# A two-layer mixer step: the samples' state products go from GpSimd to VectorE in quarters, and the first loads are reordered

### What is the reference?

```
# 8 samples x 4 heads = 32 (b,h) pairs, per layer
# mLSTM: C is 64x64, n is 64
m_new = max(lf + m, i)
dec, w = exp(lf + m - m_new), exp(i - m_new)
C = dec * C + w * outer(k, v);   n = dec * n + w * k
num, den = q @ C, q . n
# HGRN2: S is 128x64
S = exp(lf)[:, None] * S + outer(k, v)
o = q @ S
```

### What does the change do?

The state products leave GpSimd, which keeps its `partition_all_reduce` calls, and become 28 pieces of 512 elements per partition on VectorE, at most one after each pair of pages, in samples 3 to 6. The fetch of the states' small operands (with the wait for the state loads) moves from after sample 1 to after sample 2. The mLSTM decay and add become one instruction. At the start, only x and the identity are loaded by the first queue ahead of the weights; ScalarE issues the other constants; TensorE waits for these before the mixer, VectorE squares x before its setup, and GpSimd's iota moves ahead of two memsets.

```diff
@@ sync: first loads
-            for j in range(RUNS):
-                sp.dma_start(pidx[...], page_table ...).then_inc(sem("constants_loaded"), 16)
-            for dst, name in ((cst, "constants"), (gcols, "g_col"), (lbx, "lb_col"), (cbias, "c_bias")):
-                sp.dma_start(dst[:], t[name]).then_inc(sem("constants_loaded"), 16)
+            sp.dma_start(ident, t["constants"][:, K_ID:K_ID + P]).then_inc(sem("x_loaded"), 16)
@@ gpsimd
+            pool.iota(psub[:, :], [[0, 1]], base=0, channel_multiplier=1).then_inc(sem("iota_done"), 1)
             pool.memset(TM[:, :, :], 0.0).then_inc(sem("ones_set"), 1)
             pool.memset(qrb[:, :, :, :], 0.0).then_inc(sem("ones_set"), 1)
-            pool.iota(psub[:, :], [[0, 1]], base=0, channel_multiplier=1).then_inc(sem("iota_done"), 1)
...
                     pool.partition_all_reduce(lmx[:, 1, :], lmx[:, 0, :], P, RMAX).then_inc(sem("latent_max_all"), 1)
-                    if b == 1:
-                        state_d_decay(l)
-                    if b == 2:
-                        state_d_products(l)
-                    if b == 3:
-                        state_c_decay(l)
-                    if b == 4:
-                        state_c_products(l)
@@ scalar
-            act.wait_ge(sem("ones_set"), 4)
-            act.wait_ge(sem("lb_shifted"), 1)
-            act.activation(lbs[:, :, 0:H], lbs[:, :, H:2 * H], ACT.Exp).then_inc(sem("lb_exp"), 1)
+            for dst, name in ((gcols, "g_col"), (lbx, "lb_col"), (cbias, "c_bias")):
+                act.dma_start(dst[:], t[name]).then_inc(sem("constants_loaded"), 16)
+            for j in range(RUNS):
+                act.dma_start(pidx[...], page_table ...).then_inc(sem("constants_loaded"), 16)
+            act.dma_start(cst[:, P:], t["constants"][:, P:]).then_inc(sem("constants_loaded"), 16)
+            act.wait_ge(sem("ones_set"), 2)
             for c in range(KC): ... copy of x_T ...
+            act.wait_ge(sem("lb_shifted"), 1)
+            act.activation(lbs[:, :, 0:H], lbs[:, :, H:2 * H], ACT.Exp).then_inc(sem("lb_exp"), 1)
@@ vector: the loop of the squares of x stands ahead of the wait for iota_done, unchanged itself
+            def state_d_outer(j):
+                r = slice(8 * j, 8 * j + 8)
+                dve.drain()
+                dve.tensor_tensor(OUTER[:, r], rep(kd[:, r], 2, HD), rep(SI[:, X_DI:X_DI + HD], 1, 8), MUL)
+            def state_d_decay(j):
+                r = slice(8 * j, 8 * j + 8)
+                dve.tensor_tensor(STD[:, r], STD[:, r], rep(fd[:, r], 2, HD), MUL)
+            def state_d_add(j):    # drain; STD[:, r] += OUTER[:, r]
+            def state_d_query(j):  # drain; OUTER[:, r] = STD[:, r] * rep(qd[:, r], 2, HD)
+            def state_d_sum(j):
+                v = slice(16 * j, 16 * j + 16)
+                dve.drain()
+                dve.tensor_reduce(red[:, HD + 1 + 16 * j:HD + 17 + 16 * j], OUTER[:, :, v].rearrange("p k v -> p v k"), AX.X, ADD)
+            def state_c_update(l, j):
+                r = slice(8 * j, 8 * j + 8)
+                dve.drain()
+                dve.scalar_tensor_tensor(STC[:, r], STC[:, r], sst[:, 7:8], OUTER[:, r], MUL, ADD)\
+                    .then_inc(sem("states_updated"), 1)
...
+                        if b == 3 and g < 8:
+                            state_d_outer(g // 2)
+                        elif b == 3:
+                            state_d_decay(g // 2 - 4)
+                        if b == 4 and g < 8:
+                            state_d_add(g // 2)
+                        elif b == 4:
+                            state_d_query(g // 2 - 4)
+                        if b == 5 and g < 8:
+                            state_d_sum(g // 2)
+                        elif b == 5 and g == 8:
+                            state_c_scale(l)
+                        elif b == 5 and g < 14:
+                            state_c_outer(g // 2 - 5)
+                        if b == 6 and g < 4:
+                            state_c_update(l, g // 2)
+                        elif b == 6 and g == 4:
+                            state_c_norm()
+                        elif b == 6 and g < 10:
+                            state_c_query(g // 2 - 3)
+                        elif b == 6 and g < 14:
+                            state_c_sum(g // 2 - 5)
+                        elif b == 6:
+                            dve.tensor_reduce(red[:, HD:HD + 1], jq[:, 16:32], AX.X, ADD).then_inc(sem("states_summed"), 1)
...
-                    if b == 1:
+                    if b == 2:
                         dve.wait_ge(sem("state_loaded"), (l + 1) * 16 * 20)
...
-                    if b == 4:
-                        dve.wait_ge(sem("state_d_products"), l + 1)
-                        dve.tensor_reduce(red[:, HD + 1:], OUTER.rearrange("p k v -> p v k"), AX.X, ADD)...
-                    if b == 6:
-                        dve.wait_ge(sem("states_updated"), l + 1)
-                        dve.tensor_reduce(red[:, 0:HD], OUTER[:, 0:16, :].rearrange("p k v -> p v k"), AX.X, ADD)
-                        dve.tensor_reduce(red[:, HD:HD + 1], jq[:, 16:32], AX.X, ADD).then_inc(sem("states_summed"), 1)
@@ tensor
-            pe.wait_ge(sem("constants_loaded"), (RUNS + 4) * 16)
-            pe.wait_ge(sem("x_loaded"), 3 * 16)
+            pe.wait_ge(sem("x_loaded"), 4 * 16)
...
                 norm(l, 1)
+                pe.wait_ge(sem("ones_set"), 4)
+                pe.wait_ge(sem("constants_loaded"), (RUNS + 4) * 16)
```

More of the change, by code:

```diff
@@ L330, in _ @@
             sp.dma_start(xin[0:DEC, 2, :], t["x_sample"].rearrange("b s d -> (b s) d")).then_inc(sem("x_loaded"), 16)
-            for j in range(RUNS):
-                sp.dma_start(pidx[j * PAGES:(j + 1) * PAGES, DEPTH, :], t["page_table"].rearrange("o (b g) -> g (o b)", b=DEC),
-                             allow_slow_non_contiguous=True).then_inc(sem("constants_loaded"), 16)
-            for dst, name in ((cst, "constants"), (gcols, "g_col"), (lbx, "lb_col"), (cbias, "c_bias")):
-                sp.dma_start(dst[:], t[name]).then_inc(sem("constants_loaded"), 16)
+            sp.dma_start(ident, t["constants"][:, K_ID:K_ID + P]).then_inc(sem("x_loaded"), 16)
             def ffn(l, f, n0):
@@ L486, in shift @@
                             .then_inc(sem("window_shifted"), 16)
[L488 to L526, removed]
             pool.wait_ge(sem("page_runs_ready"), 1)
@@ L648, in _ @@
                             .then_inc(sem("window_max_all"), 1)
-                pool.wait_ge(sem("states_updated"), l + 1)
+                pool.wait_ge(sem("states_updated"), (l + 1) * 2)
                 for j in range(4):
@@ L671, in _ @@
             act.preload_act_table_set("natural_log_exp_and_others")
-            act.wait_ge(sem("ones_set"), 4)
-            act.wait_ge(sem("lb_shifted"), 1)
-            act.activation(lbs[:, :, 0:H], lbs[:, :, H:2 * H], ACT.Exp).then_inc(sem("lb_exp"), 1)
+            for dst, name in ((gcols, "g_col"), (lbx, "lb_col"), (cbias, "c_bias")):
+                act.dma_start(dst[:], t[name]).then_inc(sem("constants_loaded"), 16)
+            for j in range(RUNS):
+                act.dma_start(pidx[j * PAGES:(j + 1) * PAGES, DEPTH, :], t["page_table"].rearrange("o (b g) -> g (o b)", b=DEC),
+                               allow_slow_non_contiguous=True).then_inc(sem("constants_loaded"), 16)
+            act.dma_start(cst[:, P:], t["constants"][:, P:]).then_inc(sem("constants_loaded"), 16)
+            act.wait_ge(sem("ones_set"), 2)
             for c in range(KC):
@@ L1051, in _ @@
             dve.memset(sst[:, :], 0.0).then_inc(sem("stream_out"), OUT_CREDIT)
+            for c in range(KC):
+                dve.wait_ge(sem("x_copied"), c + 1)
+                dve.drain()
+                last = dve.tensor_tensor(sqx[:, :], x_T[:, c, :], x_T[:, c, :], MUL)
+                dve.drain()
+                if c < KC - 1:
+                    some = dve.tensor_tensor(ssum[:, :], ssum[:, :], sqx[:, :], ADD)
+                if c == KC - 2:
+                    some.then_inc(sem("squares_ready"), 1)
+            last.then_inc(sem("squares_ready"), 1)
             dve.wait_ge(sem("iota_done"), 1)
@@ L1080, in _ @@
                 dve.tensor_scalar(lbs[:, i, H:2 * H], lbt[:, 0, :], -1.0, 1.0, MUL, ADD)
[L1082 to L1091, removed]
             def norm(l, k):
@@ L1471, in page_sums @@
                     "p k (h d) -> p (k h) d", h=H), AX.X, ADD).then_inc(sem("page_summed"), 2)
+            qd, fd, kd = (jq[:, 32 + 32 * g:64 + 32 * g] for g in range(3))
+            mq, mk = jq[:, 0:16], jq[:, 16:32]
+            def state_d_outer(j):
[5 more added lines that the diff above has]
+                dve.tensor_tensor(STD[:, r], STD[:, r], rep(fd[:, r], 2, HD), MUL)
@@ new lines, in state_d_add @@
+            def state_d_add(j):
+                r = slice(8 * j, 8 * j + 8)
+                dve.drain()
+                dve.tensor_tensor(STD[:, r], STD[:, r], OUTER[:, r], ADD)
```

(43 more changed lines are left out.)

### What does the profiler show before the change?

How to read it: one execution, slowest core, us unless ns; L and a number is a source line. 1 busy time by engine, 2 the same in 40 slices (tenths; PEclk the granted TensorE clock), 3 DMA queues, 4 the chain that set the end, 5 groups by cost and what they waited for, 6 DMA issues and landing times.

```text
span 1772.3 us, 25830 instructions
## 1 busy us (share of the span) xinstructions
PE 1636.3 (92%) x9098; PEld 1322.8 (75%) x9098; DVE 760.0 (43%) x1408; ACT 328.1 (19%) x852; POOL 212.4 (12%) x259
## 2 busy tenths in 40 slices
PE   5999999999877899999979999999988779999998
PEld 3888885767755678888868888766776557788887
DVE  3444212766547644442134441137664666344411
ACT  1000001434544300000000000023345442000000
POOL 2000000231412300000000000003313322000000
PEclk9999999999989899999989999999999889999999
DMA  6877562311534349785468765332217133787652
GB/s 234 284 258 250 135 179 96 118 54 55 180 87 129 124 148 307 244 274 138 135 200 275 238 219 151 119 129 91 72 52 244 55 102 103 236 281 241 207 151 70
DMA packets 234651, 295.18 MB, mean 167 GB/s; under 512 B 10201, under 2 KB 215177, under 8 KB 230825
## 3 DMA queue, kind: packets, MB, share of 16 engines
q1 hardware_dynamic: 225928, 197.93, 36.9%
q0 software_dynamic: 8608, 95.79, 15.6%
HBM read 287.43 MB, written 73.33 MB: 204 GB/s over the span
## 4 chain that ended last, share of the span: by engine, by line
PE 76%; issue 10%; DVE 4%; POOL 3%; ACT 2%; DVEq 2%; POOLq 2%; ACTq 0%; DMA 0%
PE bank L1767 36%; PE bank L1784 18%; PE bank L1807 7%; PE bank L2189 3%; PE bank L2136 2%; PE bank L1813 2%; PE bank L1736 2%; POOLq L631 2%; PE bank L1961 1%; PE bank L1803 1%; PE bank L2023 1%; POOL ring L472 0%; PE bank L1810 0%; PE bank L1911 0%; POOL ring L468 0%
## 5 line engine op out<-in xcount | busy, mean ns | idle before, releaser
L1767 PE MATMUL bank<-h_T,ring 128*128 128x264 f32 x2816 | 636.0, 390 | 15.6 <-DVE h_T L1096 15.6
L1767 PEld LDWEIGHTS bank<-h_T,ring 128*128 128x128 f32 x2816 | 540.5, 192 | 111.4 <-DVE h_T L1096 17.6
L1784 PE MATMUL bank<-act_T,ring 128*128 128x264 f32 x1408 | 313.9, 386 | 0.0
L1784 PEld LDWEIGHTS bank<-act_T,ring 128*128 128x128 f32 x1408 | 267.5, 190 | 45.8
L1103 DVE TENSOR_SCALAR sg<-sg 128x264 f32<-128x264 f32 x88 | 26.2, 298 | 350.0 <-ACT sg L705 350.0
L1105 DVE RECIPROCAL sg<-sg 128x264 f32<-128x264 f32 x88 | 158.7, 1803 | 6.4
L1807 PE MATMUL bank<-ring,h_T 128*128 128x256 f32 (+2 forms) x512 | 155.4, 458 | 3.2 <-DVE h_T L1096 3.2
L2136 PE MATMUL bank<-wuk,TM 128*128 128x288 f32 x512 | 150.2, 440 | 0.0
L705 ACT ACTIVATE sg<-bank 128x264 f32<-128x264 f32 x88 | 34.4, 391 | 614.9 <-PE bank L1767 614.9
L1807 PEld LDWEIGHTS bank<-ring,h_T 128*128 128x128 f32 x512 | 97.1, 194 | 51.5 <-issue 38.4
L1116 DVE SCALAR_TENSOR_TENSOR x_T<-bank,x_T 128x264 f32<-128x264 f32 x32 | 13.8, 433 | 259.3 <-PE bank L1784 259.3
(11 more groups left out here) (412 smaller groups left out, 1449.7 us busy)
## 6 DMA issues: line engine op xcount, KB each, us to landing
ring<-in_w_gate SPq DMA_DIRECT2D x44, 1024.0 KB, 7.4
ring<-in_w_up SPq DMA_DIRECT2D x44, 1024.0 KB, 9.7
ring<-in_w_down SPq DMA_DIRECT2D x64, 704.0 KB, 6.3
out_s_swa_k<-in_cache_swa_k POOLq DMA_DIRECT2D x16, 2047.0 KB, 9.7
out_s_swa_v<-in_cache_swa_v POOLq DMA_DIRECT2D x16, 2047.0 KB, 15.1
ring<-in_w_in SPq DMA_DIRECT2D x16, 1024.0 KB, 6.6
ring<-in_w_in SPq DMA_DIRECT2D x16, 512.0 KB, 4.4
ring<-in_w_out SPq DMA_DIRECT2D x8, 1024.0 KB, 7.6
```

The costliest lines, as they stand in the source:

```text
L1767: last = pe.matmul(bank(2 * q + g, P, NT), w[:, g, c, q * P:(q + 1) * P], h_T[:, c, :], start=(c == 0), stop=(c == KC - 1))
L1784: last = pe.matmul(bank(4 + m % 2, P, NT), w[:, c, :], act_T[:, c, :], start=(c == 0), stop=(c == FT - 1))
```

### What were the times without the change?

| | |
|---|---|
| median of three runs | 1773.7 us |
| profiled execution | 1773.86 us, span 1772.3 us |
| TensorE matmul | 1636.3 us busy (92%) |
| VectorE | 760.0 us (43%) |
| ScalarE | 328.1 us (19%) |
| GpSimd | 212.4 us (12%) |
| mean granted TensorE clock | 0.969 of full |

### What was expected?

The prediction took VectorE as the limit of the four samples, at 15 to 17 us each against TensorE's 13. From 1773.7 it took 9 (head) and 20 (sample stages), giving 1745, plus 1 for state preparation: 1746 us, range 1728 to 1762.

### What happened to the run time?

The edit hardly moved the run time (-0.42%).

The changed kernel takes 1766.8 us (median of 5 runs, 1765.1 to 1768.2) against 1773.7: ratio 0.9958, 95% interval 0.9938 to 0.9977. That is 7 us faster, outside the forecast range of 1728 to 1762 us. The profiled execution took 1767.56 us, its span is 1766.0 us.

The account below looks back on a forecast made before the run.

Parts of the forecast that it names:

- the head: Kernel start: x and the identity first in the queue bring the first normalised tile at 20 to 21 us, gaining about 9 us once.
- the two sample stages: Sample stage of both layers: state products leaving GpSimd save 10 us per layer, 20 in all.
- VectorE becomes the limit: Four samples per layer: VectorE works 15 to 17 us a sample against TensorE's 13; about 64 us instead of 74.
- way to the other side: Samples: drains and products delay page sums, 19.5 us each; late constants eat the start's gain: 1780 us; slower had chance 0.02.
- TensorE's lower clock: Sample stage: TensorE is granted a lower clock after its gaps, and this goes with the change; no separate size.
- The three parts: Layer 0's samples: GpSimd's 7 us turns to the maximum, VectorE's stretched operations (6 to 7 us), TensorE's reduced clock; all go.
- The price of a piece: VectorE, per layer: 22 products and 6 sums of 512 elements at 0.65 to 0.7 us each with the drain, about 19 us.
- a side branch: Kernel start: if the other constants share DMA engines with the weights and come late, the gain is 6 us; no chance given.
- The 1 us for the state preparation: Sample stage: state preparation is no longer hidden after the change and adds 1 us to the kernel.
- moving the wait for the loads gives nothing: Sample stage: waiting for state loads one sample later gains nothing, as VectorE next stands for the first maximum anyway.

### Why was the prediction wrong?

The prediction was 1746 us, 9 from the head and 20 from the two sample stages. The kernel takes 1766.8 us, 7 below the 1773.7 before, and all of the gain is the head's: the new start put alone on the kernel before gave a ratio of 0.9951 (0.9933 to 0.9969), the whole change 0.9958 (0.9938 to 0.9977).

**The main cause: the move from GpSimd to VectorE paid back what it won.** In each layer the state work lies in four of the eight samples. With the products on GpSimd they took 74.1 us in layer 0 and 78.2 in layer 1; with no state products at all, 53.4 in both; with the products on VectorE, 75.9 and 76.1. So the GpSimd costs of 21 to 25 us per layer were real and went, and 22.5 us of new ones took their place in layer 0. Of these, 12.6 us (66.0 - 53.4) are the state work on a VectorE that has become the limit, and 9.9 us (75.9 - 66.0) are what its lateness with one copy adds: waits of TensorE, slower matmuls behind them, and idleness of VectorE itself. The 66.0 us are those of the changed kernel with that copy made earlier.

**The step that failed is the one that made the sample time out of VectorE's work alone: VectorE becomes the limit, so the four samples take about 64 us instead of 74.** They took 75.9. The work was priced well: VectorE is busy 61.8 us in them. It was not the whole. The sum put nothing for a dependence that runs backwards: TensorE can't begin a new sample's pages before VectorE has copied the summed values of an older one, and VectorE's program makes that copy only behind the second last of a sample's eight page pairs. Before, TensorE stood 3.8 us for it in the whole stage, which looked like nothing. With VectorE late, it stands 12.6 us in the four samples, up to 3.9 at a time, and its next eight page products take 2.9 to 4.2 us instead of 2.2. VectorE, the limit, then has no squares to sum and idles 9.3 us in the same stretch. With the copy made two page pairs earlier, and nothing else changed, the four samples took 66.0 us in either layer, the granted clock rose from 0.87 to 1.00 of full, and the kernel took 1748.8 us (ratio 0.9852 to the kernel before). That is 18 us less, within 3 of the forecast. The same move in the kernel before changed nothing (1.0005, interval 0.9988 to 1.0022), so the wait is made by the change and was no fault of its own. The prediction's way to the other side came near in size: it put 19.5 us on a sample, and they took 19.0. But there the samples were to fall behind page by page, and the traces show one long wait per sample.

**The clock.** The prediction counted on TensorE's lower clock going away with its gaps. In the changed kernel there were new gaps: behind idle times of 2.8 and 3.5 us TensorE had half the speed, 1.2 instead of 2.4 GHz, for the next eight products (4.19 us). The page "TensorE: Matmul & The Clock Gate" of the Trainium skill, section "What's actually happening", says the array's clock follows how busy it has been recently and is halved in the idle state; the halved speed behind these two waits agrees. In the four samples TensorE was busy 61.0 us, and with the earlier copy 52.4; it stood 15.0 and 14.0 us. So on TensorE's side the loss is mostly slower matmuls, but they appear with the late copy and go with it. Length alone doesn't say which gap costs the clock: in the kernel before, TensorE stood 3.67 us once in these samples and came back at the full clock, the eight products behind it in 2.21 us.

```profile
546.01 1.06 PE L2023 MATMUL bank<-ring,decs 128*4 128x128 f32 x32 [3.67 <-DVE mxs L1464]
546.99 2.21 PE L2136 MATMUL bank<-wuk,TM 128*128 128x288 f32 x8
```

In the changed kernel:

```profile
567.75 0.59 PE L2059 MATMUL bank<-cst,TM 128*128 128x4 f32 x2 [3.47 <-DVE TM L1392]
...
568.63 4.19 PE L2163 MATMUL bank<-wuk,TM 128*128 128x288 f32 x8
```

**The excess before, named rightly.** The prediction read 13.1 us for the first of the four samples and 20.3 for each of the other three, which is 21.6 us of excess. The three parts that it named were the 7 us GpSimd needs between elementwise work and a maximum, VectorE's operations stretched while GpSimd multiplies, and the lower clock. Leaving the state products out removed all three and took 20.7 us off the four samples in layer 0, 24.8 in layer 1. The stretched ones had two inputs in SBUF: `ctxT<-bsum` took 4.30 us instead of 0.17, `h_T<-h_T,U` 3.27 instead of 0.95, while the page sums kept their 0.67 to 0.69 us. The page "SBUF — State Buffer" of the Trainium skill, section "Who interferes with whom", says that a VectorE instruction with two SBUF inputs contends with a GpSimd instruction that reads SBUF, and that a reduction never does; the trace agrees. The second of them in the kernel before, while GpSimd was in a multiplication of 3.62 us that began at 545.22:

```profile
546.38 3.27 DVE L1625 TENSOR_TENSOR h_T<-h_T,U 128x768 f32<-128x768 f32 x1
```

None of the stretching was left in the changed kernel's samples: there the first took 0.17 us and the second 0.94 to 0.96 us each time.

**The price of a piece.** The products were forecast at 0.65 to 0.7 us with the drain; they take 0.69 us, 0.61 of it before the next one starts, and the drain comes on top: a product with a drain starts 0.77 to 0.78 us after the page sum ahead of it, other instructions 0.60. The sums were forecast alike and take 1.01 to 1.09 us. For 6 sums that is about 2 us per layer too little. With all 28 pieces cut to a few elements VectorE had 14.6 us less work and the four samples took 59.1 us instead of 75.9. These 16.8 us are not the price of the work alone, since TensorE's wait for the late copy fell with it, from 12.6 to 4.8 us. Against the 66.0 us of the full pieces with the earlier copy, the cut pieces gain only 6.9 us.

**The head: the direction right, the size 6 to 7 us by the first tile instead of 9.** The transposes began at 7.37 us and the squares at 9.81, as estimated. The first normalised tile came at 23.04 instead of 20 to 21, and 29.82 before; with the new start alone it came at 24.11. The times of whole runs are too coarse to tell these sizes from 9: the new start alone gained 7.7 us by the medians, 5.5 to 11.9 by the interval. VectorE has to compute page indices and bounds before that tile, and for them it waits for the last of the constants, 1.5 MB that ScalarE issues at 8.19 us behind the page table and that land at 19.41, while the weights load too. The prediction named this case, with 6 us, as a side branch; it was the case.

**The 1 us for the state preparation was not there.** With the fetch of the states' small operands in the changed kernel put back from behind sample 2 to behind sample 1 the kernel took 1767.1 us, the same. Sample 2 is paced by TensorE, which has just stood 8 to 10 us for the first maximum. That moving the wait for the loads gives nothing was right: VectorE stands 10.3 us for the first maximum in its place.

**What is open.** Why GpSimd's first maximum of a layer comes only after the state loads have landed was not tried. How much of the 9.9 us would be left if TensorE stood as long at the full clock is open too: no run parts the wait from the slower matmuls behind it.

### What carries over to other kernels?

When work moves to an engine that becomes the limit by it, price more than the work: list what other engines wait for from that engine, and where in its program it gives that out. A hand-over that sits late but had slack becomes a stall for the supplier, and the stall comes back as idleness of the limit itself. So move such hand-overs to the earliest place where their input is ready in the same step as the work; here one copy, two page pairs earlier, was worth 18 us with the new placement and nothing with the old.

### What did the runs show of the hardware that was not expected?

The sums over a strided view were dearer than those over the inner order: 512 elements per partition took 1.01 to 1.09 us as `p k v -> p v k`, and 0.69 us as the page sum, which reads in order. The two also differ in their results, 16 or 32 against 8 per partition, and no run parts this from the order. TensorE was at half speed after an idle time of only 2.8 us in this stage (eight products of 128x288 took 4.19 us instead of 2.19), and at full speed after one of 3.67 us in the kernel before. With the waits for the copy, 2.5 to 3.9 us once per sample, it was busy about 2 us more per sample than without them (61.0 against 52.4 us in four).
